# Neighbourhood attention with both pairs of heads of a row as one unit, and GpSimd dividing the second pair's probabilities

## The edit

A unit is now one row with both pairs of heads: 1024 columns instead of 512, and 16 units in a pass. The two score products of a row are issued one after the other, pair 0 from partitions 0 to 63 into bank 0 and pair 1 from partitions 64 to 127 into bank 1, so the scores have one buffer of two banks; VectorE signals that it is free once the bias is added. The transposes go to one buffer of two banks. Bias, maximum and reciprocal are each one VectorE instruction for both pairs; the exponentials remain two; the copy of the transposed probabilities is one of 1024 columns. VectorE divides pair 0 and GpSimd divides pair 1, each with a signal of its own, and TensorE waits for the second only before its fifth transpose. The transposed probabilities move to another buffer.

```diff
-    probs, pT = mix[:, 5 * T:5 * T + 3 * BAND], mix[:, 5 * T + 3 * BAND:5 * T + 5 * BAND]
+    probs, pT = mix[:, 5 * T:8 * T], core.work[:, 2 * T:4 * T]
...
-            def score(i, n):
-                p, r = units[n]
-                s0 = row_start(r) * COLS_W
-                if n >= 2:
-                    pe.wait_ge(max_ready, i * U + (n - 1))
-                nc.tensor.matmul(core.bank(n % 2), qbd[64 * p:64 * p + 64, r * P:(r + 1) * P],
-                                 kS[64 * p:64 * p + 64, s0:s0 + BAND], start=True, stop=True).then_inc(scores_ready, 1)
...
+            def score(i, r):
+                s0 = row_start(r) * COLS_W
+                if r >= 1:
+                    pe.wait_ge(scores_taken, i * ROWS + r)
+                for p in range(2):
+                    rows = slice(64 * p, 64 * p + 64)
+                    last = nc.tensor.matmul(core.bank(p), qbd[rows, r * P:(r + 1) * P], kS[rows, s0:s0 + BAND],
+                                            start=True, stop=True)
+                last.then_inc(scores_ready, 1)
+
+            def weigh(i, r):
...
+                pe.wait_ge(pT_ready, i * ROWS + (r + 1))
+                for p in range(2):
+                    for c in range(BAND // P):
+                        vt = v[:, (first + c) * P + 64 * p:(first + c) * P + 64 * p + 64]
+                        at = (r % 2) * T + p * BAND + c * P
+                        last = nc.tensor.matmul(core.ps[64 * p:64 * p + 64, 4 * BANK + r * P:4 * BANK + (r + 1) * P],
+                                                vt, pT[:, at:at + P], start=(c == 0), stop=(c == BAND // P - 1))
                 last.then_inc(pv_done, 1)
...
+                for r in range(ROWS):
+                    if r + 2 < ROWS:
+                        score(i, r + 2)
+                    if r >= 1:
+                        pe.wait_ge(pT_ready, i * ROWS + r)
+                    for c in range(T // P):
+                        if c % (BAND // P) == 0:
+                            pe.wait_ge((p0_ready, p1_ready)[c * P // BAND], i * ROWS + (r + 1))
+                        at = (r % 3) * T + c * P
+                        last = nc.tensor.transpose(core.bank(2, P, c * P), probs[:, at:at + P], core.ident[:, :])
                     last.then_inc(p_turned, 1)
-                    if n >= 1:
-                        weigh(i, n - 1)
-                weigh(i, U - 1)
+                    if r >= 1:
+                        weigh(i, r - 1)
+                weigh(i, ROWS - 1)
                 pe.wait_ge(out_taken, i + 1)
+
+        @block.gpsimd
+        def _(pool):
+            with pool.Fori(0, 2) as i:
+                for r in range(ROWS):
+                    s, c = probs[:, (r % 3) * T + BAND:(r % 3 + 1) * T], (r % 2) * 8
+                    pool.wait_ge(inverse_ready, i * ROWS + (r + 1))
+                    pool.sem_inc(row_seen, 1)
+                    nc.gpsimd.tensor_scalar(s, s, col[:, c + 5:c + 6], None, ALU.mult).then_inc(p1_ready, 1)
...
+                def turned(r):
+                    act.wait_ge(p_turned, i * ROWS + (r + 1))
+                    if r >= 2:
+                        act.wait_ge(pv_done, i * ROWS + (r - 1))
+                    nc.scalar.activation(pT[:, (r % 2) * T:(r % 2 + 1) * T], core.bank(2, T), ACT.Identity) \
+                        .then_inc(pT_ready, 1)
+
+                for r in range(ROWS):
+                    act.wait_ge(max_ready, i * ROWS + (r + 1))
+                    for p in range(2):
+                        s, c = probs[:, (r % 3) * T + p * BAND:(r % 3) * T + (p + 1) * BAND], (r % 2) * 8 + p
+                        nc.scalar.activation(s, s, ACT.Exp, bias=col[:, c:c + 1], accum_out=col[:, c + 2:c + 3]) \
+                            .then_inc(exp_ready, 1)
+                    if r >= 1:
+                        turned(r - 1)
+                turned(ROWS - 1)
...
+                def soft(r):
+                    off = (row_start(r) - r + NA_KR - 1) * COLS_W
+                    s, c = probs[:, (r % 3) * T:(r % 3 + 1) * T], (r % 2) * 8
+                    dve.wait_ge(scores_ready, i * ROWS + (r + 1))
+                    if r >= 3:
+                        dve.wait_ge(p_turned, i * ROWS + (r - 2))
+                    own.link(nc.vector.tensor_tensor(pair(s), pair(core.bank(0, T)),
+                                                     pair(bias[:, :])[:, :, off:off + BAND], ALU.add))
+                    dve.sem_inc(scores_taken, 1)
+                    nc.vector.tensor_reduce(out=col[:, c:c + 2], in_=pair(s), axis=AX.X, op=ALU.max,
                                             negate=True).then_inc(max_ready, 1)
 
+                def divide(r):
+                    c = (r % 2) * 8
+                    dve.wait_ge(exp_ready, i * (2 * ROWS) + (2 * r + 2))
+                    own.link(nc.vector.reciprocal(col[:, c + 4:c + 6], col[:, c + 2:c + 4]))
+                    dve.sem_inc(inverse_ready, 1)
+                    s = probs[:, (r % 3) * T:(r % 3) * T + BAND]
+                    nc.vector.tensor_scalar(s, s, col[:, c + 4:c + 5], None, ALU.mult).then_inc(p0_ready, 1)
 
                 soft(0)
+                for r in range(ROWS):
+                    if r + 1 < ROWS:
+                        soft(r + 1)
+                    divide(r)
```

More of the change, by code:

```diff
@@ L1419, in neighbourhood_attention @@
     bias = sb("bias", [P, 2 * REL_R * COLS_W])
-    probs, pT = mix[:, 5 * T:5 * T + 3 * BAND], mix[:, 5 * T + 3 * BAND:5 * T + 5 * BAND]
+    probs, pT = mix[:, 5 * T:8 * T], core.work[:, 2 * T:4 * T]
     flip, edge = sb("flip", [P, P]), sb("edge", [P, COLS_W])
-    col = sb("col", [P, 2 * 4])
+    col = sb("col", [P, 2 * 8])
     kS, vS = core.work[:, 0:T], core.work[:, T:2 * T]
@@ L1425, in neighbourhood_attention, with raw_view @@
     n_bias = REL_R * COLS_W
-    units = [(p, r) for p in range(2) for r in range(ROWS)]
-    U = len(units)
+    pair = lambda b: b.rearrange("p (h k) -> p h k", h=2)
     sems = ("const", "raw_loaded0", "raw_loaded1", "staged", "flipped", "bias_ready", "v_turned", "v_ready", "scores_ready",
-            "max_ready", "exp_ready", "p_ready", "p_turned", "pT_ready", "pv_done", "out_taken", "dve_own")
+            "scores_taken", "max_ready", "exp_ready", "p0_ready", "p1_ready", "inverse_ready", "row_seen", "p_turned", "pT_ready", "pv_done", "out_taken",
+            "dve_own")
     with core.phase("na", *sems) as (
             block, const, raw_loaded0, raw_loaded1, staged, flipped, bias_ready, v_turned, v_ready, scores_ready,
-            max_ready, exp_ready, p_ready, p_turned, pT_ready, pv_done, out_taken, dve_own):
-        def raw_view(i, pair):
+            scores_taken, max_ready, exp_ready, p0_ready, p1_ready, inverse_ready, row_seen, p_turned, pT_ready, pv_done, out_taken,
+            dve_own):
+        def raw_view(i, which):
             head = REL_R * RPB_W
-            return [bass.AP(tensor=rpb.tensor, offset=i * (4 * head) + (2 * pair + hh) * head,
+            return [bass.AP(tensor=rpb.tensor, offset=i * (4 * head) + (2 * which + hh) * head,
                             ap=[[1, COLS_W], [RPB_W, REL_R], [1, COLS_W]]) for hh in range(2)]
@@ L1444, in _ @@
             with sp.Fori(0, 2) as i:
[L1445 to L1449, removed]
+                for p in range(2):
+                    sp.wait_ge(flipped, i * 2 + (p + 1))
+                    for hh, view in enumerate(raw_view(i, p)):
+                        sp.dma_start(raw[p][hh * COLS_W:(hh + 1) * COLS_W, :].rearrange("p (r c) -> p r c", c=COLS_W),
+                                     view).then_inc((raw_loaded0, raw_loaded1)[p], 16)
         @block.tensor
@@ L1454, in _ @@
             pe.sem_inc(flipped, 2)
-            def score(i, n):
-                p, r = units[n]
+            def score(i, r):
                 s0 = row_start(r) * COLS_W
-                if n >= 2:
-                    pe.wait_ge(max_ready, i * U + (n - 1))
-                nc.tensor.matmul(core.bank(n % 2), qbd[64 * p:64 * p + 64, r * P:(r + 1) * P],
-                                 kS[64 * p:64 * p + 64, s0:s0 + BAND], start=True, stop=True).then_inc(scores_ready, 1)
-            def weigh(i, n):
-                p, r = units[n]
+                if r >= 1:
[5 more added lines that the diff above has]
+                last.then_inc(scores_ready, 1)
@@ L1472, in weigh @@
                 last.then_inc(pv_done, 1)
             with pe.Fori(0, 2) as i:
-                for pair in range(2):
-                    pe.wait_ge((raw_loaded0, raw_loaded1)[pair], i * 32 + 32)
+                for p in range(2):
+                    pe.wait_ge((raw_loaded0, raw_loaded1)[p], i * 32 + 32)
                     for at in range(0, n_bias, 480):
-                        last = nc.tensor.matmul(core.bank(2 * pair + at // 480, 480), flip[:, :], raw[pair][:, at:at + 480],
+                        last = nc.tensor.matmul(core.bank(2 * p + at // 480, 480), flip[:, :], raw[p][:, at:at + 480],
@@ L1546, in _ @@
                 dve.sem_inc(staged, 1)
```

(17 more changed lines are left out.)

## The program it belongs to

```python
def neighborhood_attention(q, k, v, rpb):
    ...
    row_start = jnp.clip(r - kh // 2, 0, rows - kh)
    row_idx = row_start[:, None] + jnp.arange(kh)[None, :]
    ...
    s = jnp.einsum('brqhd,brjkhd->bhrqjk', qg, kband).astype(jnp.float32) * (dh ** -0.5)
    ...
    s = jnp.where(col_ok[None, None, None, :, None, :], s + bias[None], -jnp.inf)
    p = jax.nn.softmax(s.reshape(B, H, rows, GRID_W, kh * GRID_W), axis=-1)
    p = p.reshape(B, H, rows, GRID_W, kh, GRID_W).astype(v.dtype)
    out = jnp.einsum('bhrqjk,brjkhd->brqhd', p, vband)
    return out.reshape(B, S, H * dh)
```

## Where the time went without the edit

| what | value |
|---|---|
| median of three runs | 3750.2 us (3747.88 to 3750.95) |
| profiled execution: its own time | 3748.47 us |
| profiled execution: its span | 3746.4 us |
| mean granted TensorE clock over the span | 0.959 |
| busy over the span: PE, DVE, ACT, POOL | 3436.4, 1799.8, 1121.7, 1158.9 us |
| stretch 1425 to 1512 us (first pass, units under way), granted clock | 0.92 |
| the same stretch, busy: PE, DVE, ACT, POOL | 85.89, 61.22, 43.29, 0.00 us |
| stretch 1535 to 1623 us (second pass), busy: PE, DVE, ACT, POOL | 86.59, 58.97, 43.25, 0.00 us |
| reciprocal (L1572), scaling (L1573) on DVE, mean of one | 153, 486 ns |
| exponential (L1525) and its sum's read, copy of the transposed (L1520), mean of one | 721, 187, 598 ns |

### Its profile

One profiled execution on the slowest core, in us unless ns is written; L12 is line 12 of the kernel. 1 busy time (PEld: TensorE's weight loads), 2 busy tenths in 40 slices (PEclk: granted clock), 3 DMA queues, 4 the chain that ended last, 5 costly groups with the idle time before them and its releaser, 6 DMA issues. The chain is left out here.

```text
span 3746.4 us, 43261 instructions
## 1 busy us (share of the span) xinstructions
PE 3436.4 (92%) x15928; PEld 2718.0 (73%) x15928; DVE 1799.8 (48%) x2129; ACT 1121.7 (30%) x2150; POOL 1158.9 (31%) x1369
## 2 busy tenths in 40 slices
PE   6999989999999998989858999979899799999997
PEld 5667868888888884557636668867776578888886
DVE  4554233313232446638644566657423654544546
ACT  3333123111111324421133354455423421111113
POOL 3222323222222330014203326546612332222222
PEclk8999999999999998889979999989999899999998
DMA  3000111111111111011101101112321111111112
GB/s 88 25 23 27 39 31 48 48 48 48 50 48 48 48 40 23 0 32 40 31 22 48 29 21 35 32 48 88 96 32 45 45 51 48 48 48 49 51 48 76
DMA packets 363348, 163.53 MB, mean 44 GB/s; under 512 B 78128, under 2 KB 360240, under 8 KB 363184
## 3 DMA queue, kind: packets, MB, share of 16 engines
q1 hardware_dynamic: 356080, 161.28, 15.4%
q10 hardware_dynamic: 7104, 0.03, 0.1%
HBM read 157.07 MB, written 4.19 MB: 43 GB/s over the span
## 5 line engine op out<-in xcount | busy, mean ns | idle before, releaser
L239 POOL TENSOR_TENSOR ff_lo<-ff_raw,ff_hi 128x256 fp32r<-128x256 f32 x312 | 267.3, 858 | 615.6 <-ACT ff_hi L218 615.6
L331 POOL TENSOR_TENSOR cf_lo<-cf_raw,cf_hi 128x256 fp32r<-128x256 f32 x280 | 221.0, 800 | 522.9 <-ACT cf_hi L325 522.4
L218 ACT ACTIVATE ff_hi<-ff_raw 128x256 fp32r<-128x256 f32 x312 | 129.9, 417 | 646.8 <-PE psum_all L263 641.2
L347 PE MATMUL psum_all<-h_hi,cf_hi 128*128 128x512 f32 x704 | 278.4, 395 | 13.6 <-POOL cf_lo L331 8.0
L347 PE MATMUL psum_all<-h_lo,cf_hi 128*128 128x512 f32 x704 | 277.3, 394 | 0.0
L347 PE MATMUL psum_all<-h_hi,cf_lo 128*128 128x512 f32 x704 | 277.0, 393 | 0.0
L263 PE MATMUL psum_all<-ff_in_hi,ff_hi 128*128 128x512 f32 x608 | 237.5, 391 | 0.0
L263 PE MATMUL psum_all<-ff_in_lo,ff_hi 128*128 128x512 f32 x608 | 236.5, 389 | 0.0
L263 PE MATMUL psum_all<-ff_in_hi,ff_lo 128*128 128x512 f32 x608 | 236.5, 389 | 0.0
L325 ACT ACTIVATE cf_hi<-cf_raw 128x256 fp32r<-128x256 f32 x280 | 110.8, 414 | 400.4 <-PE psum_all L347 395.3
L263 PE MATMUL psum_all<-h_hi,dr_hi 128*128 128x512 f32 x448 | 184.1, 411 | 18.4 <-POOL dr_lo L239 10.7
(11 more groups left out here) (466 smaller groups left out, 8416.2 us busy)
## 6 DMA issues: line engine op xcount, KB each, us to landing
cf_raw<-ffn_w_up_dram SPq DMA_DIRECT2D x88, 256.0 KB, 2.9
ff_raw<-w_up_dram SPq DMA_DIRECT2D x64, 256.0 KB, 2.7
ff_raw<-w_down_dram SPq DMA_DIRECT2D x64, 256.0 KB, 2.7
dr_raw<-w_in_dram SPq DMA_DIRECT2D x56, 256.0 KB, 2.8
cf_raw<-ffn_w_down_dram SPq DMA_DIRECT2D x48, 256.0 KB, 2.7
mp_raw<-w_in_dram SPq DMA_DIRECT2D x36, 256.0 KB, 2.8
wh_raw<-w_in_dram SPq DMA_DIRECT2D x32, 256.0 KB, 2.8
ca_raw<-ca_wo_dram SPq DMA_DIRECT2D x32, 256.0 KB, 2.7
```

The lines of the kernel that those rows point to most:

```text
L218: self.nc.scalar.activation(self.hi[slot][:, :], self.raw[raw][:, at:at + 2 * P], ACT.Copy) \
L239: self.nc.gpsimd.tensor_tensor(self.lo[slot][:, :], self.raw[raw][:, at:at + 2 * P], self.hi[slot][:, :].bitcast(F32), ALU.subtract).then_ ...
L331: self.nc.gpsimd.tensor_tensor(self.lo[slot][:, :], self.raw[piece % self.RAWS][:, at], self.hi[slot][:, :].bitcast(F32), ALU.subtract).th ...
L347: last = self.nc.tensor.matmul(out[:, at:at + step], wt[slot][:, w], x[:, x_at], start=(k == 0 and m == 0), stop=(k == self.kts[t] - 1 and ...
```

## Forecast, written ahead of the run

The prediction took TensorE to bound both neighbourhood attention loops before and after: 32 rows x 1.07 us = 34 us gained, less 7 us for filling and draining, leaves 27 us: 3723 us, between 3712 and 3737.

## Measured

The edit saved 1.0% of the run time.

The changed kernel takes 3709.45 us (median; 3708.11 to 3714.06) where the kernel before takes 3750.18 us: 40.7 us less, a ratio of 0.9895 with a 95% interval of 0.9877 to 0.9912.

A forecast was written before the change was run, and what follows sets the result against it.

The forecast's parts named there:

- two score products side by side take 1.06 us: Neighbourhood attention loops, TensorE: a row's two score products run at the same time, 1.06 us together, as in the first block.
- the weighing and transposes stay at 2 x 1.61 us: Same loops, TensorE: transposes and weighing keep 1.61 us for each pair of heads, so a row needs about 4.3 us.
- GpSimd's half comes in time, so TensorE still bounds: GpSimd's scaling stays under 1.64 us, begins about with the next scores, and its half is turned only 1.6 us later.
- The slow case of the forecast: GpSimd and VectorE hold each other up, second half over 2 us late, row 5.6 us: about 3767 us; slower, chance 0.04.
- 4.25 us: Predicted TensorE time of a row in the two loops, instead of 5.32 us, as switches between kinds of work are halved.
- filling and draining cost 7 us: Filling and draining each of the two loops with units of double size costs some 3.5 us, 7 us in all.
- 34 - 7 = 27 us: Predicted gain: 32 rows x 1.07 us = 34 us, less 7 us for filling and draining, leaves 27 us.

## Review

### Why the prediction missed, though its direction was right

**Main cause.** TensorE bound the stage before, with 85.89 us of work in 87 us, and the change puts products of the two pairs next to each other, which then run at the same time. With every other property of the change kept and only TensorE's order altered so that no such neighbours are left but at the ends of a pass, the kernel took 3743.33 us, 10.0 us below the kernel before, where the changed kernel is 40.7 us below. About three quarters of the gain is this.

**The step "two score products side by side take 1.06 us" held.** The forecast took it from the same shape in the first block. It came out at 1.06 us in each row, against 2.10 us before. This stands in the Trainium skill, TensorE: Matmul & The Clock Gate, section "Why this matters for your kernels": slices of a short contraction that lie in different row groups run concurrently. The trace agrees, with four records in the time of two. The different halves of the partitions do it, not the different banks of PSUM that the two products write. The first two scores of a pass of the kernel before lie in two banks but both belong to pair 0, and at a granted clock of 1.00 their four records took 1.98 us, against 1.13 us for the same number after the change:

```profile
1423.90 1.98 PE L1460 MATMUL psum_all<-work,na_q_blockdiag 64*128 64x512 f32 x4 [0.78 <-DVEq L1553]
```

**The step "the weighing and transposes stay at 2 x 1.61 us" failed; it is the largest error.** The weighing has 64 output columns to a pair, in PSUM partitions 0 to 63 or 64 to 127. Once both pairs stand in one unit, products overlap where the pair changes, and a row's weighing fell from 2.04 to 1.51 us: 0.53 x 32 = 17 us that the forecast left out. With transposes put between the two pairs it was 2.02 us again, and with the pairs in turn at every product it fell to 1.02 us. That a pair's products add up in one place is not what makes them slow: eight transposes, which add up nothing, took 1.03 us, as long as eight records of one pair's weighing. The same page of the Trainium skill, in the same section, calls output slices in different column groups symmetric to row groups; the traces agree, most plainly with sixteen records in the time of eight. The kernel before already had such rows: the third block's weighing, eight records of the same shape with two products to a pair, took 0.60 us (2111.72 to 2112.32), where eight records of one pair took 1.02 us in this stage:

```profile
2111.72 0.66 PE L2054 MATMUL psum_all<-wh_level,mix 128*64 128x128 f32 x8
```

The forecast looked at a score product elsewhere and did not look for this one.

**The step "GpSimd's half comes in time, so TensorE still bounds" failed too, the other way.** The forecast put GpSimd's scaling under 1.64 us and the fifth transpose 1.6 us after its start, which was to be that of the next scores. It takes 1.80 us, it starts 0.50 us after those scores, and the overlap of the weighing makes TensorE come sooner. In the changed kernel's row at 1461.96 us, engine by engine:

```profile
1461.96 1.13 PE L1464 MATMUL psum_all<-work,na_q_blockdiag 64*128 64x512 f32 x4
1462.05 0.16 DVE L1592 RECIPROCAL na_col<-na_col 128x2 f32<-128x2 f32 x1
...
1462.46 1.80 POOL L1521 TENSOR_SCALAR mix<-mix,na_col 128x512 f32<-128x512 f32 x1 [2.65 <-DVEq L1593]
...
1463.02 0.66 PE L1507 MATMUL psum_all<-ident,mix 128*128 128x128 f32 x4
...
1464.32 0.66 PE L1507 MATMUL psum_all<-ident,mix 128*128 128x128 f32 x4 [0.64 <-POOL mix L1521]
```

GpSimd starts at 1462.46 us and ends at 1464.26 us; the fifth transpose follows at 1464.32 us. VectorE takes one row's addition and maximum and then divides the row before it. The chain from the end of the one row's scores (1459.49 us) through its addition and maximum, the other row's reciprocal and GpSimd's scaling is 4.8 us. TensorE gets to that other row's second half after transposes, weighing, scores and the first four transposes, 1.03 + 1.51 + 1.06 + 0.58 = 4.2 us. With the weighing at 2.02 us it would be 4.7 us, by this sum, and hardly a wait would be left (an estimate). TensorE waits 0.64 us, and this delay gives the next row's chain just the time it lacks. So every second row waits. It is 0.85 us longer than its neighbour, as some 0.15 us come on top where the transposes are parted, and the mean row is 4.03 us instead of 3.60 us: 0.43 x 32 = 14 us given back. With VectorE dividing both pairs the row was 3.60 us and the kernel took 3698.65 us, 54.6 us below the kernel before. The slow case of the forecast, a half over 2 us late and a row of 5.6 us, did not come, and its two numbers do not fit each other: 4.25 us and 2 us are more than 6 us. VectorE needs 0.48 us for what takes GpSimd 1.80 us. The Trainium skill, GPSIMD Engine Reference, section "Engine selection", calls GpSimd roughly line-rate for one input; this operation differs, with 1.80 us for 512 columns, and the measurement decides.

**The step "filling and draining cost 7 us" failed, and this carried the time out of the range.** The first transpose did come later, 8.15 and 7.20 us after a pass's first score instead of 4.79 us. But a pass took 71.0 us, about 16.0 x 4.03 + 6.5 us; before, 92.6 = 32 x 2.66 + 7.5 us. The ends are 1 us cheaper a pass, and not 3.5 us dearer. The forecast had no term for how the kernel before starts a pass. Near the start, four of its units took 15.80 us (1426.69 to 1442.49) where four others take 10.64 us, and 15.85 us in the second pass. That is 5.2 of the 7.5 us. The stretches from a pass's first score show why (length; busy time of PE, PEld, DVE, ACT and POOL with counts; then the granted clock), of the kernel before and then of the changed one:

```profile
1423.90:1440.00 16.10, 15.29 (x39) 7.82 (x40) 10.18 (x19) 6.61 (x15) 0.00 (x0) 0.58 0.16 32
```

```profile
1427.12:1442.00 14.88, 10.54 (x47) 4.85 (x48) 12.52 (x15) 7.70 (x17) 4.03 (x3) 0.77 0.18 40
```

Before, TensorE was busy nearly all the time while most of the stretch was granted at the lower of the clock's two levels (0.58 in the mean), so the pass paid for it in full. In the changed kernel the lower level held for less of the stretch (0.77), and for a part of it TensorE waited for VectorE in any case. Ahead of a pass the two hardly differ: in the 16 us before the first score TensorE was busy for 6.66 of 15.90 us in the kernel before, and for 6.51 of 16.10 us in the changed one. Why the lower level held for less, no run shows.

**The sum again.** Forecast: 34 - 7 = 27 us. Add 17 us for the weighing, 4 us because scores and transposes together save 1.19 and not 1.07 us a row, and 9 us because the ends cost nothing but gained 2 us; take off 14 us for GpSimd. That makes 43 us, the two passes' 43.2 us. The measured 40.7 us is less by 2 to 3 us. The profiled executions lose 5 us outside the stage, 3.2 us ahead of it and 2.0 us behind it, partly at a slower clock in the first block; whether that is steady is not shown. Two errors of 17 and 14 us nearly cancelled, which was luck, and the ends carried the time out of the range.

### What to carry to other kernels

Where TensorE bounds a stage, look at which products stand next to each other: those on different halves of the partitions that they read, or of those that they write, ran at the same time here, and the finest alternation shortened the weighing most (a row's weighing 2.04, 1.51 and 1.02 us with none, one and seven changes of pair). Search the trace for every shape that the change makes neighbours, not for the most evident one alone. Where a stage starts after a quiet stretch, look at the granted clock of its first microseconds too, before a cost is given to filling and draining. Before work is moved to a slower engine, time the whole chain that it closes against the period that the bottleneck will have after the change, not against the one it has now.

### What the runs showed of the hardware

- A wait of 0.64 us can show up in every second round only, when the delay itself gives the next round the time that it lacks; the cost must then be read from two rounds, not from one (here rows of 3.60 and 4.45 us, 0.43 us a row in the mean).
- GpSimd's scaling of 128 x 512 float32 values by a value to a partition took 1.80 us (1798 to 1803 ns in the mean) in every kernel that had it; VectorE took 0.48 to 0.49 us.
- Eight transposes in one run took 1.03 us, two runs of four 2 x 0.59 us: the one change of kind more cost TensorE 0.15 us.
- In the trace of the changed kernel, 34 products of unchanged code took 7.35 us at a granted clock of 0.80 where they had taken 5.57 us at 1.00. Together the code outside the stage took 5 us more in that profiled execution.
- In the kernel before, the first 16.10 us of a pass had a granted clock of 0.58 with TensorE busy for 15.29 us, and four units took 15.80 us instead of 10.64 us.
